# Order of gate work and weight splitting on ScalarE and VectorE in the expert stage of a two-layer trunk

**Profiler page.** How to read it: one execution, slowest core, us unless ns; L and a number is a source line. 1 busy time by engine, 2 the same in 40 slices (tenths; PEclk the granted TensorE clock), 3 DMA queues, 4 the chain that set the end, 5 groups by cost and what they waited for, 6 DMA issues and landing times.

```text
span 4325.8 us, 51635 instructions
## 1 busy us (share of the span) xinstructions
PE 3402.1 (79%) x21518; PEld 2780.1 (64%) x21518; DVE 1838.0 (42%) x2581; ACT 1138.7 (26%) x1515; POOL 96.2 (2%) x108
## 2 busy tenths in 40 slices
PE   8795676658868879999797667656777868999996
PEld 3794433346656769997497443336656758899996
DVE  0326643353343342210323663245344346777775
ACT  1312122210010131110212112221010136677774
POOL 0000000000000000000000000000000010010001
PEclk9896676678887789999898577667677879999997
DMA  7220000002111011211121000000000027898995
GB/s 298 78 69 10 1 2 0 0 20 78 50 49 39 34 39 68 78 68 59 39 69 49 1 3 0 0 0 1 1 1 1 2 83 277 326 345 332 346 340 194
DMA packets 61114, 373.20 MB, mean 86 GB/s; under 512 B 7472, under 2 KB 13600, under 8 KB 19872
## 3 DMA queue, kind: packets, MB, share of 16 engines
q1 hardware_dynamic: 50848, 335.04, 21.3%
q0 software_dynamic: 8288, 25.79, 1.6%
q10 hardware_dynamic: 1824, 10.15, 0.6%
HBM read 356.05 MB, written 14.90 MB: 86 GB/s over the span
## 4 chain that ended last, share of the span: by engine, by line
PE 66%; DVE 16%; DMA 7%; ACT 5%; issue 3%; DVEq 2%; POOL 0%; ACTq 0%; POOLq 0%; SPq 0%
PE ps L414 12%; PE ps L418 6%; PE ps L904 4%; PE ps L437 4%; DMA ring<-stream_d 3%; PE ps L958 3%; PE ps L648 3%; PE ps L665 2%; PE ps L761 2%; PE ps L774 2%; PE ps L568 2%; PE ps L773 2%; PE ps L677 2%; PE ps L962 2%; DMA work<-moe_hs,work 2%
## 5 line engine op out<-in xcount | busy, mean ns | idle before, releaser
L414 PE MATMUL ps<-work_r,work_r 128*128 128x320 f32 x3328 | 521.8, 315 | 84.7 <-DVE work_r L1465 84.7
L1038 ACT ACTIVATE work<-ps 128x512 f32<-128x512 f32 (+9 forms) x494 | 200.1, 437 | 1417.9 <-PE ps L791 328.1
L414 PEld LDWEIGHTS ps<-work_r,work_r 128*128 128x128 f32 x3328 | 503.1, 192 | 86.6 <-ACT work_r L1038 44.3
L1986 DVE TENSOR_TENSOR moe_w_r<-ring,moe_w_r 128x2048 fp32r<-128x2048 f32 x204 | 465.0, 2290 | 166.8 <-ACT moe_w_r L1038 165.0
L1038 ACT ACTIVATE moe_w_r<-ring 128x2048 fp32r<-128x2048 f32 x204 | 388.2, 1913 | 136.6 <-PE ps L962 75.2
L958 PE MATMUL ps<-moe_w_r,moe_x_r 128*128 128x256 f32 x2176 | 288.6, 286 | 2.2 <-DVE moe_x_r L1993 2.2
L958 PEld LDWEIGHTS ps<-moe_w_r,moe_x_r 128*128 128x128 f32 x2176 | 271.4, 192 | 2.6 <-issue 2.6
L418 PE MATMUL ps<-work_r,work_r 128*128 128x320 f32 x1664 | 260.9, 309 | 0.0
L418 PEld LDWEIGHTS ps<-work_r,work_r 128*128 128x128 f32 x1664 | 248.3, 188 | 0.0
L568 PE MATMUL ps<-work 64*128 64x128 f32 x1280 | 154.9, 410 | 81.9 <-DVE work L1614 60.9
L437 PE MATMUL ps<-ring,cs 128*2 128x256 f32 x768 | 182.8, 387 | 21.7 <-DMA const<-const_d 16.7
(11 more groups left out here) (339 smaller groups left out, 5097.0 us busy)
## 6 DMA issues: line engine op xcount, KB each, us to landing
ring<-stream_d SPq DMA_DIRECT2D x317, 1024.0 KB, 6.6
moe_ys<-work POOLq DMA_DIRECT2D x34, 256.0 KB, 4.5
sw<-sw_d ACTq DMA_DIRECT2D x2, 2336.0 KB, 18.2
x<-x_in ACTq DMA_DIRECT2D x1, 2560.0 KB, 22.5
moe_hs<-work POOLq DMA_DIRECT2D x5, 512.0 KB, 2.9
y<-x SPq DMA_DIRECT2D x5, 512.0 KB, 3.5
const<-const_d ACTq DMA_DIRECT2D x1, 1860.0 KB, 14.4
work<-moe_who POOLq DMA_DIRECT2D x17, 2.0 KB, 5.3
```

Of the source, the lines that this page charges most:

```text
L414: mm(out, stat(hi, k), mov(x_, k, i), start=(k == 0 and x_ == 0), stop=False)
L1038: return act(dst, src, ACT.Copy)
L1986: tt(moe_part(j, 1), ring[:, r * PAIR:(r + 1) * PAIR], moe_part(j, 0).bitcast(F32), ALU.subtract).then_inc(w_lo[0], 1)
```

**Old kernel.**

| quantity | before |
|---|---|
| median of 3 runs | 4331.46 us (4327.44 to 4336.58) |
| profiled execution | 4327.44 us, span 4325.8 us |
| TensorE matmul busy (PE) | 3402.1 us, 79% of the span |
| VectorE busy (DVE) | 1838.0 us, 42% |
| ScalarE busy (ACT) | 1138.7 us, 26% |
| expert stage, 3900 to 4000 us: PE, DVE, ACT busy | 94.13, 76.11, 76.34 us of 100 |
| the same stretch: granted TensorE clock, DMA busy share | 0.98, 0.89 |

**Computes.**

```python
def swiglu(h, w1, w3, w2):
    return (jax.nn.silu(h @ w1) * (h @ w3)) @ w2

def moe_swiglu(h, router_w, router_b, w1, w3, w2):
    logits = (h @ router_w).astype(jnp.float32) + router_b.astype(jnp.float32)
    top_logit, top_idx = lax.top_k(logits, TOP_K)
    ...
    for e in range(N_EXPERTS):
        out = out + gates[..., e:e + 1] * swiglu(h, w1[e], w3[e], w2[e])
    return out
```

**Modification.** In `expert_tile` of ScalarE, for even j of 2, 4 and 6, the Silu of gate (j - 2) / 2 now follows the rounding of weight block j + 2, where it came ahead of it. In `expert_tile` of VectorE, the multiply of that gate follows the subtraction of the same block. The gate's splitting at odd j, and everything behind the loop over j, keep their places. TensorE, GpSimd and the DMA queues have the same lists as before.

```diff
@@ ScalarE
             def expert_tile(s, last):
 
                 for j in range(EXP_UP):
-                    if j >= 2 and j % 2 == 0:
-                        gate_in(s, (j - 2) // 2)
                     weight_hi(s, j + 2)
-                    if j >= 2 and j % 2:
-                        gate_hi(s, (j - 2) // 2)
+                    if j >= 2:
+                        (gate_in if j % 2 == 0 else gate_hi)(s, (j - 2) // 2)
@@ VectorE
             def expert_tile(s, last):
 
                 for j in range(EXP_UP):
-                    if j >= 2 and j % 2 == 0:
-                        gate_mul(s, (j - 2) // 2)
                     weight_lo(s, j + 2)
-                    if j >= 2 and j % 2:
-                        gate_lo(s, (j - 2) // 2)
+                    if j >= 2:
+                        (gate_mul if j % 2 == 0 else gate_lo)(s, (j - 2) // 2)
```

**After the run.** Run time went up by 3.0%.

| | before | after |
|---|---|---|
| median | 4329.45 us (4 runs) | 4458.72 us (4444.33 to 4468.83, 4 runs) |
| ratio, 95% interval | 1 | 1.0301 (1.026 to 1.0343) |
| profiled execution, span | 4327.44, 4325.8 us | 4438.68, 4437.1 us |
| first to last transpose of a gate (L949) | 3593.9 to 4257.2, 663.3 us | 3595.9 to 4368.6, 772.7 us |

The kernel became 3.0% slower. The two traces run alike up to the expert stage, which starts 2 us apart; of the 111.3 us that the spans differ, 109.4 us lie between the first and the last gate transpose.

The account below looks back on a forecast made before the run. TensorE was taken to bound the expert stage. Stands of 5.7 us less 2.1 us of gather wait plus 0.6 us give 4.2 us a tile, times 17 tiles 71 us: 4402 us, range 4368 to 4436 us.

Parts of the forecast that it names:

- What bounds the stage: Expert stage: the path runs through TensorE, whose matmuls never wait for a weight half; the gate product is ready only just in time.
- The length of the stands: TensorE ahead of the gate transposes: about 1.7 us at gates 1 and 2, 2.3 us at gate 0, 5.7 us a tile.
- What the gather gives back: Expert stage: a later TensorE waits less for the token gather, at most 30.3 us in 14 waits, 2.1 us a tile.
- The term that failed: Expert stage: 0.6 us a tile added for the gate's low half and for matmuls slowed after a stand.
- The forecast's way to no loss: Roundings and subtractions run ahead once TensorE has stood; stands shrink to the 2 us a tile the gather hides; time stays 4331 us.

**Why the prediction missed the size and had the direction.**

The main cause, first: with the change, TensorE stands ahead of the transposes of gates 0, 1 and 2, three of the gate's four quarters, in each of 17 tiles, because VectorE multiplies the gate only after it has subtracted a whole weight block of 2.29 us, which in turn waits for ScalarE's 1.91 us rounding. TensorE's wait for the gate product went from 4.7 to 102.8 us, and the matmuls behind many of these stands ran at the lower clock. With the transposes moved one pair later, and the changed order kept, the kernel took 4325.61 us, the time of before (ratio 0.9997, 0.9977 to 1.0018).

- **What bounds the stage: right.** The prediction took TensorE's list as the path, with the gate product only just in time and weight halves never awaited. ScalarE's waits for weight blocks from DMA fell from 52.5 to 9.6 us while the kernel became slower, so the loss is not in the weight stream.
- **The length of the stands: right.** Forecast were 1.7 us for gates 1 and 2 and 2.3 us for gate 0, 5.7 us a tile. The trace shows 1.79 us for gates 1 and 2, and for gate 0 2.34 us in most tiles and up to 2.91 us where a block came late from DMA; 102.8 us over 17 tiles is 6.0 us. The forecast rested on VectorE and ScalarE taking their lists strictly in order, which the trace bears out: the Silu was done at 3964.71, and the multiply began at 3965.26, when the subtraction ended. The Trainium skill says so too ("TensorE: Matmul & The Clock Gate", section "Architectural detail: the array is 16× 32×32, not 1× 128×128"): ScalarE and VectorE have strictly first-in, first-out queues.
- **Which half of the change makes them.** The prediction added up rounding, subtraction and multiply and did not split the loss. With only the Silu put behind the rounding on ScalarE the kernel took 4346.31 us (1.0048); with only the multiply put behind the subtraction on VectorE it took 4489.82 us (1.0383), more than the 4458.72 us of both. There the Silu delays the rounding that the subtraction waits for, which makes the stands 21.5 us longer in all, and more of the matmuls behind them are slow, which makes TensorE busy 31 us longer.
- **What the gather gives back: right.** Forecast were 2.1 us a tile, 36 us in 17 tiles, a little more than there was: the gather's wait went from 31.8 us to nothing, 1.9 us a tile.
- **The term that failed: 0.6 us a tile, 10 us in all, for the gate's low half and for matmuls slowed after a stand.** It measured 48.4 us. The low half alone cost 14.6 us more, 0.9 us a tile. The slowed matmuls cost 33.8 us more in the trace, 2.0 us a tile. Their price could have been read before, behind a wait for the gather: twelve matmuls took 2.91 us there instead of 1.68. After the change sixteen took 3.16 us instead of 2.08, and with their eight followers (1.65 instead of 1.12 us) a stand costs about 1.5 us more. In the trace after, 12 of 36 stands of 1.5 to 2.0 us and 11 of 15 longer ones were followed by such matmuls. With extra matmuls in the stands, and the gate product just as late, the kernel took 4403.45 us (1.017 against 1.0301), and the stage ran at a granted clock of 1.00 where it had 0.95. So about 1.3% of the 3.0% is the clock. The other 1.7%, 77 us, is the stands and the low half less the gather, close to the 71 us that were forecast. The Trainium skill tells of the clock in the same way ("TensorE: Matmul & The Clock Gate", section "What's actually happening"): the throttled state is the default and activity lifts it; the fall from 1.00 to 0.55 behind a stand, and the run with the stands filled, agree.
- **The forecast's way to no loss, roundings and subtractions that run ahead once TensorE has stood, did not come.** Roundings did not run ahead: each needs a slot that a used pair frees, and ScalarE's waits for TensorE in front of the rounding rose from 75.2 to 203.3 us.

One part is open: the profiled execution took 4438.68 us and the median is 20 us above it. The trace accounts for what it holds. Over the five runs of the change, time and the mean granted clock of the whole program go together, from 4438.68 us at 0.826 to 4468.83 us at 0.817, so more slow matmuls in the longer runs would fit; where they were was not seen. It would also fit that filling the stands took 55 us off the median, more than the 33.8 us of slow matmuls in the trace.

**What to carry to other kernels.**

Ahead of a move of long work in front of short work on an in-order engine, look in the trace for the consumer of the short work and count its slack from the event that releases both: here 2.9 us of one pair against 1.91 + 2.29 + 0.41 = 4.6 us. A loss of this kind can be taken back at either end, by the old order or by the consumer coming one pair later. Price a stand of TensorE with the slower matmuls behind it, here about 1.5 us whenever the clock fell, beside the stand itself.

**What the runs showed of the hardware that was not expected.**

Stands as short as 1.8 us were followed, in a third of the cases, by matmuls at the lower clock, and the part of the loss that this made, 1.3% of 3.0%, was nearly as large as that of the stands. 42 extra matmuls in each tile, whose results nobody reads, made the kernel with the change faster, from 4458.72 to 4403.45 us.
